# Releasing the slots of a weight ring explicitly, and a stream of its own for the head projections

## The edit

A slot of the ring is now released by a call after the last matmul that reads it, and its next load is issued at that call, up to four groups deep. In pass 2 the projections of q, v and g of an HGRN head, of v and g of a retention head, and the ada tiles leave stream a for a fourth stream, a0. It may run ahead of the head that is being scanned, until the head before last is finalized. Stream a0 has the PSUM bank pj[0] alone, and stream a pj[1] alone; the rope's rotation matmul writes the bank that it was computed from. In the rope the DVE product with the cosine is recorded ahead of the rotation matmul.

```diff
-            def issue_loads(upto):
-                while wstate["issued"] < min(upto, len(wsched)):
+            released = set()
+
+            def issue_loads():
+                while wstate["issued"] < len(wsched):
                     i = wstate["issued"]
+                    if i >= NSLOT and (i - NSLOT) not in released:
+                        break
...
             def next_w(expect):
...
-                issue_loads(i + NSLOT - 1)
+                issue_loads()
+                while wstate["issued"] <= i:
+                    hk = S.hooks.get(threading.get_ident())
...
+                    hk(lambda: -1.0 if can_go() else 1e30)
+                    issue_loads()
                 wstate["used"] += 1
-                return ring[i % NSLOT]
+                return ring[i % NSLOT], i
+
+            def release(i):
+                released.add(i)
+                issue_loads()
...
-            def rope_evac(pb, dst, do_rope, U):
+            def rope_evac(pb, dst, do_rope, U, pr_=None):
...
                 S.op("act", lambda e: e.activation(out=Qt.ap, in_=pb.ap, func=AF.Copy), reads=[pb], writes=[Qt])
-                pr = next_pj()
+                S.op("dve", lambda e: e.tensor_tensor(out=e1.ap, in0=pb.ap, in1=rp[:, 0, :], op=ALU.mult),
+                     reads=[pb, ropeb], writes=[e1])
+                pr = pr_ if pr_ is not None else next_pj()
                 S.op("pe", lambda e: e.matmul(pr.ap, lhsT=rmat_bf.ap, rhs=Qt.ap, start=True, stop=True),
                      reads=[rmat_bf, Qt], writes=[pr])
...
+                def stream_a0(hook):
+                    for h in range(len(heads0)):
+                        gate(hook, lambda: prog["c"] < h - 1)
+                        heads0[h](h)
+                        prog["a0"] = h + 1
+
                 def stream_a(hook):
                     for k in range(n):
                         gate(hook, lambda: prog["b"] < k - 1)
-                        if heads is not None and k % 2 == 0:
+                        if heads0 is not None:
+                            gate(hook, lambda: prog["a0"] < k // 2 + 1)
+                        elif heads is not None and k % 2 == 0:
                             gate(hook, lambda: prog["c"] < k // 2 - 1)
...
+                        def a0_fn(hh_, mh=mh):
+                            mixer, h = mh // 4, mh % 4
+                            Hd = Hs[mh % 2]
+                            ada_some(4, pj[0])
+                            s1, i1 = next_w(("in", 3))
+                            s2, i2 = next_w(("in", 2 if mixer == 0 else 1))
+                            hold[mh] = (s1, i1)
+                            if mixer == 0:
+                                proj(s1, 0, pj[0])
+                                S.op("act", lambda e: e.activation(out=Hd["qF"].ap, in_=pj[0].ap, func=AF.Silu),
+                                     reads=[pj[0]], writes=[Hd["qF"]])
+                                proj(s2, 0, pj[0])
+                                v_evac(pj[0], True, Hd)
+                                proj(s2, 1, pj[0])
+                            else:
+                                proj(s1, 2, pj[0])
+                                v_evac(pj[0], True, Hd)
+                                proj(s2, 0, pj[0])
+                            release(i2)
+                            S.op("act", lambda e: e.activation(out=Hd["sgb"].ap, in_=pj[0].ap, func=AF.Silu),
+                                 reads=[pj[0]], writes=[Hd["sgb"]])
...
                         def a_fn(k, mixer=mixer, h=h, mh=mh, d=d):
                             U, Hd = Us[k % 2], Hs[mh % 2]
-                            if d == 0:
-                                ada_some(4)
...
+                            s1, i1 = hold[mh]
                             if mixer == 0:
-                                pz = next_pj()
-                                proj(hold["s1"], 1 + d, pz)
-                                gate_evac(pz, l, d, h, d == 1, U)
+                                proj(s1, 1 + d, pj[1])
+                                if d == 1:
+                                    release(i1)
+                                gate_evac(pj[1], l, d, h, d == 1, U)
                                 hgrn_prep(Hd["qF"], d == 1, False, U)
                             else:
+                                if d == 0:
+                                    proj(s1, 0, pj[1])
+                                    rope_evac(pj[1], Hd["qF"], not prompt, U, pj[1])
+                                    proj(s1, 1, pj[1])
+                                    release(i1)
+                                    rope_evac(pj[1], Hd["kF"], not prompt, U, pj[1])
                                 ret_prep(Hd, d == 1, l, d, h, False, U)
```

More of the change, by code:

```diff
@@ L477, in next_w, with can_go @@
                 assert wsched[i][0] == expect[0] and wsched[i][3] == expect[1], (i, wsched[i][0], wsched[i][3], expect)
-                issue_loads(i + NSLOT - 1)
+                issue_loads()
+                while wstate["issued"] <= i:
+                    hk = S.hooks.get(threading.get_ident())
+                    assert hk is not None, "weight ring exhausted: a live group was not released"
+                    def can_go():
+                        j = wstate["issued"]
+                        return j > i or j < NSLOT or (j - NSLOT) in released
+                    hk(lambda: -1.0 if can_go() else 1e30)
+                    issue_loads()
                 wstate["used"] += 1
-                return ring[i % NSLOT]
+                return ring[i % NSLOT], i
+            def release(i):
+                released.add(i)
+                issue_loads()
             def wtile(slot, t):
@@ L486, in body, with ada_tile @@
             ada_done = {0: 0, 1: 0}
-            def ada_tile(l, j):
-                slot = next_w(("ada", 1))
+            def ada_tile(l, j, pb_=None):
+                slot, wi = next_w(("ada", 1))
                 wf = slot.ap[:, 0:2048].bitcast(F32)
-                pm = next_pj()
+                pm = pb_ if pb_ is not None else next_pj()
                 for kc in range(KC):
@@ L495, in ada_tile @@
                          reads=[slot, small], writes=[pm], n=64, f=4.0)
+                release(wi)
                 o_ = O_MOD + l * 96 + 2 * j
@@ L508, in ada_tile, with ada_some @@
                                 op0=ALU.add, op1=ALU.mult), reads=[small, par], writes=[small])
-            def ada_some(n):
+            def ada_some(n, pb_=None):
                 for _ in range(n):
@@ L513, in ada_some @@
                         l_, j_ = ada_todo.pop(0)
-                        ada_tile(l_, j_)
+                        ada_tile(l_, j_, pb_)
             def xcols(b, kc):
@@ L725, in rope_evac @@
                 Qt, e1, e2 = U["Qt"], U["e1"], U["e2"]
+                rp = ropeb.ap.rearrange("p (a t) -> p a t", a=2)
                 S.op("act", lambda e: e.activation(out=Qt.ap, in_=pb.ap, func=AF.Copy), reads=[pb], writes=[Qt])
-                pr = next_pj()
+                S.op("dve", lambda e: e.tensor_tensor(out=e1.ap, in0=pb.ap, in1=rp[:, 0, :], op=ALU.mult),
+                     reads=[pb, ropeb], writes=[e1])
+                pr = pr_ if pr_ is not None else next_pj()
                 S.op("pe", lambda e: e.matmul(pr.ap, lhsT=rmat_bf.ap, rhs=Qt.ap, start=True, stop=True),
                      reads=[rmat_bf, Qt], writes=[pr])
-                rp = ropeb.ap.rearrange("p (a t) -> p a t", a=2)
-                S.op("dve", lambda e: e.tensor_tensor(out=e1.ap, in0=pb.ap, in1=rp[:, 0, :], op=ALU.mult),
-                     reads=[pb, ropeb], writes=[e1])
                 S.op("dve", lambda e: e.tensor_tensor(out=e2.ap, in0=pr.ap, in1=rp[:, 1, :], op=ALU.mult),
@@ L762, in body, with run_units @@
             bndb = [[Buf(bnd_d[b, :, mh, :]) for mh in range(8)] for b in range(4)]
-            def run_units(units, heads=None):
-                prog = {"a": 0, "b": 0, "c": 0}
+            def run_units(units, heads=None, heads0=None):
+                prog = {"a": 0, "b": 0, "c": 0, "a0": 0}
                 n = len(units)
@@ L794, in stream_c @@
                         prog["c"] = h + 1
-                S.run_streams([stream_a, stream_b] + ([stream_c] if heads is not None else []))
+                fns = [stream_a, stream_b]
+                if heads is not None:
+                    fns.append(stream_c)
+                if heads0 is not None:
+                    fns.append(stream_a0)
+                S.run_streams(fns)
             def pass1(l):
@@ L809, in a_fn @@
                             U, Hd = Us[k % 2], Hs[k % 2]
-                            slot = next_w(("in", 2))
+                            slot, wi = next_w(("in", 2))
                             pz = next_pj()
@@ L850, in pass2 @@
                     hold = {}
+                    heads0 = []
+                    for mh in range(8):
+                        def a0_fn(hh_, mh=mh):
[19 more added lines that the diff above has]
```

(13 more changed lines are left out.)

## The program it belongs to

```python
def chunk_scan(q, k, v, logf, s0):      # chunks of 64 tokens
    def step(S, blk):
        ...
        o = jnp.einsum("bhts,bhsv->bhtv", A, vc) + jnp.einsum("bhtd,bhdv->bhtv", qc * jnp.exp(bcum), S)
        S = jnp.exp(b_last)[..., 0, :, None] * S + jnp.einsum("bhsd,bhsv->bhdv", kc * jnp.exp(b_last - bcum), vc)
        return S, o
...
proj = h @ p["w_in"]
qa, zf, zb, ia, ga, qb, kb, vb, gb = jnp.split(proj, IN_OFFSETS, axis=-1)
o_a, S_a = bidirectional_scan(silu(qa), k_f, k_b, ia, lg_f, lg_b, s0_h)   # gates from zf, zb
o_a = head_norm(o_a, ...) * silu(ga)
o_b, S_b = bidirectional_scan(rope(qb), rope(kb), rope(kb), vb, gam_f, gam_b, s0_r)
o_b = head_norm(o_b, ...) * silu(gb)
x = x + g_m * (concat(o_a, o_b) @ p["w_out"])
x = x + g_f * ((silu(gate) * up) @ p["w_down"])      # gate, up = split(norm(x) @ w_up)
```

## Where the time went without the edit

| what | value |
|---|---|
| time, median of 2 runs (lowest, highest) | 6197.57 us (6105.71, 6289.44) |
| the profiled execution: its time, its span | 6078.66 us, 6077.5 us |
| busy, share of the span: PE, ACT, DVE, POOL | 61%, 33%, 31%, 17% |
| chain that ended last, by engine | PE 47%, ACT 15%, DVE 14%, issue 11%, POOL 6% |
| L553, projection matmuls 128x512 bf16 | x7168, mean 439 ns |
| PE waits for weights, L493 at the start | 308.7 us, once |
| L658, state update on DVE 128x128, HGRN | x832, mean 347 ns |
| ACT_TABLE_LOAD at 4680.20 and 4687.63 us, around the Silu of q and g | 1.28 us each |

### One profiled run, no edit

One profiled execution on the slowest core, in us unless ns is written; L12 is line 12 of the kernel. 1 busy time (PEld: TensorE's weight loads), 2 busy tenths in 40 slices (PEclk: granted clock), 3 DMA queues, 4 the chain that ended last, 5 costly groups with the idle time before them and its releaser, 6 DMA issues.

```text
span 6077.5 us, 59963 instructions; the slowest of 8 cores (6061.1 to 6077.5 us)
## 1 busy us (share of the span) xinstructions
PE 3689.7 (61%) x18128; PEld 1780.8 (29%) x18128; DVE 1909.9 (31%) x3671; ACT 1998.5 (33%) x2956; POOL 1015.2 (17%) x926
## 2 busy tenths in 40 slices
PE   0067776775575457558558665574584575566557
PEld 0054444532232223223223222232231232222223
DVE  0013333223422332431441544323423422432432
ACT  0022224224323332532432445325314323432431
POOL 0001112202301220320230113202301301310320
PEclk9986666687687668669678776787696687678668
DMA  9933322236138316113014121140131132123013
GB/s 124 138 107 90 90 82 73 90 106 111 39 90 131 61 44 147 41 36 122 33 40 125 47 62 39 49 136 33 33 120 52 34 89 77 35 58 111 29 43 115
DMA packets 141979, 468.25 MB, mean 77 GB/s; under 512 B 14560, under 2 KB 41312, under 8 KB 138464
## 3 DMA queue, kind: packets, MB, share of 16 engines
q1 hardware_dynamic: 135744, 406.74, 22.6%
q0 software_dynamic: 5920, 57.67, 8.3%
HBM read 504.21 MB, written 75.50 MB: 95 GB/s over the span
## 4 chain that ended last, share of the span: by engine, by line
PE 47%; ACT 15%; DVE 14%; issue 11%; POOL 6%; SPq 5%; DMA 1%; another core or an unknown queue 1%; DVEq 1%; ACTq 0%; POOLq 0%
PE pj L553 23%; PE pj L958 6%; DVE ms_s L658 5%; SPq L171 5%; PE pj L493 4%; PE pj L936 3%; ACT ms_s L637 2%; PE pS L640 2%; DVE ms_s L582 2%; PE pA L635 2%; ACT hT_s L546 2%; POOL ms_s L604 1%; DVE ms_s L543 1%; PE pj L533 1%; PE pF L702 1%
## 5 line engine op out<-in xcount | busy, mean ns | idle before, releaser
L553 PE MATMUL pj<-hT_s,ring_s 128*128 128x512 bf16 x7168 | 2078.4, 439 | 296.0 <-ACT hT_s L546 240.6
L553 PEld LDWEIGHTS pj<-hT_s,ring_s 128*128 128x128 bf16 x7168 | 755.2, 109 | 1328.2 <-issue 748.5
L635 PE MATMUL pA<-ident_bf,ms_s 128*128 128x128 bf16 x832 | 138.2, 281 | 674.4 <-DVE ms_s L589 526.2
L493 PE MATMUL pj<-small_s,ring_s 128*128 128x2 f32 x1536 | 325.5, 322 | 335.6 <-DMA ring_s<-ada_w 308.7
L569 POOL TENSOR_SCALAR ms_s<-ms_s,small_s 128x512 f32<-128x512 f32 x104 | 79.8, 768 | 2402.6 <-ACT ms_s L566 2217.8
L493 PEld LDWEIGHTS pj<-small_s,ring_s 128*128 128x128 f32 x1536 | 312.1, 287 | 361.2 <-issue 342.6
L958 PE MATMUL pj<-ms_s,ring_s 128*128 128x512 bf16 x1760 | 381.5, 379 | 12.0 <-DVE ms_s L952 12.0
L658 DVE SCALAR_TENSOR_TENSOR ms_s<-ms_s,pS 128x128 f32<-128x128 f32 x832 | 288.5, 347 | 245.3 <-PE pS L640 166.5
L531 ACT ACTIVATE ms_s<-xT_s 128x512 bf16<-128x512 f32 x248 | 144.5, 622 | 663.3 <-DVE xT_s L960 371.7
L658 DVE SCALAR_TENSOR_TENSOR ms_s<-ms_s,small_s,pS 128x128 f32<-128x128 f32 x832 | 288.3, 346 | 223.2 <-PE pS L640 127.4
L952 DVE TENSOR_TENSOR ms_s<-pj,ms_s 128x512 bf16<-128x512 f32 x220 | 152.1, 691 | 653.6 <-PE pj L553 606.8
(11 more groups left out here) (110 smaller groups left out, 4537.8 us busy)
## 6 DMA issues: line engine op xcount, KB each, us to landing
ring_s<-w_up_b SPq DMA_DIRECT2D x220, 512.0 KB, 3.7
ring_s<-w_in_b SPq DMA_DIRECT2D x80, 768.0 KB, 4.3
ring_s<-w_down_b SPq DMA_DIRECT2D x80, 704.0 KB, 4.2
ring_s<-ada_w SPq DMA_DIRECT2D x96, 512.0 KB, 4.3
ring_s<-w_in_b SPq DMA_DIRECT2D x88, 512.0 KB, 4.8
w_up_b<-w_up POOLq DMA_DIRECT2D x8, 2816.0 KB, 123.3
ring_s<-w_out_b SPq DMA_DIRECT2D x20, 768.0 KB, 4.9
w_down_b<-w_down POOLq DMA_DIRECT2D x16, 704.0 KB, 70.5
```

What stands on the lines that cost most here:

```text
L493: S.op("pe", lambda e: e.matmul(pm.ap[:, 0:2], lhsT=wf[:, kc * 128:(kc + 1) * 128], rhs=sm(O_SC + 2 * kc, 2), start=(kc == 0), stop=(kc == ...
L553: S.op("pe", lambda e: e.matmul(pb.ap, lhsT=w[:, kc * 128:(kc + 1) * 128], rhs=hT_t[:, kc, :], start=(kc == 0), stop=(kc == KC - 1)), read ...
L635: S.op("pe", lambda e: e.transpose(pT_t[:, 4 + j, :], Kh.ap[:, j * 128:(j + 1) * 128], ident_bf.ap), reads=[Kh, ident_bf], writes=[pT], n=128)
```

## Expected

The prediction took the second-pass mixers to be bound by the serial recording of stream a, nothing saturated. 39 us a block over ten blocks gives 390 us, from about 6100 to 5710 us, range 5540 to 5890.

## On the chip

The kernel now needs 1.3% more time.

| | before | after |
|---|---|---|
| median of all runs, us | 6179.14 (10 runs) | 6275.02 (11 runs) |
| lowest run, us | 6074.88 | 6145.32 |
| ratio after/before, 95% interval | | 1.0128 (1.0076 to 1.0179) |

The kernel became 1.3% slower, clear of noise; the forecast was 5710 us, 6.4% less than the 6100 that it started from.

What follows compares the result with a forecast made beforehand.

Steps and rivals of the forecast that it cites:

- deeper weight prefetch: Weight loads of the whole kernel: gives about nothing, since the only long wait for weights is the start-up.
- the HGRN term: HGRN heads in second-pass mixers: q, v, g matmuls run one head ahead in PE's gaps; 41.0 to 35-36 us, 5.5 a head.
- the way to the other side: Rival, mixers: early projections and table loads delay the scan chain, 2 to 3 us lost on 80 heads; 6250 us; slower 0.04.
- The table loads: HGRN heads: q and g Silu, now apart, may each bring a pair of 1.28 us loads; hence 35 to 36 us.
- Retention: Retention heads, 34.1 us each: L611 can come some 8 us sooner after the key evacuation; 5 us a head counted.
- The start of a block: Start of each second-pass mixer block: one bank serializes q, v and g, costing 3 us.
- 39 us: Gain per second-pass mixer block: 4 x 5.5 + 4 x 5 = 42 us, less 3 us for the start.
- The block with the ada tiles: Second-pass block with the ada tiles: may give some more than the 39 us of each block.

## Looking back

### Why the prediction was wrong

**The main cause of the slowdown is one small load held back by the weight ring.** The prediction gave deeper weight prefetch a term of about nothing, since the only long wait for weights was at the start. That was right for the weights and wrong for the queue that they share. SyncE issues the transfers in recorded order. With the explicit release the ring load of the next free slot is recorded at once, and SyncE stands there until PE has read the slot, 52.4 us in block 2 of layer 0. The 64 KB boundary state of the first head is recorded behind it, and so it was asked for 53 us after, not 1 us before, the conversion of the second layer's weights (15.4 MB in that window). It landed 88.4 us later, and the first head's scan waited 79.3 us for it; another 17.8 us were lost in block 1. Before, a single wait of 41.1 us was there. The explicit release alone, on the kernel before, lengthened the ten mixers by 81 us and made 6159.70 us as lowest run against 6074.67; loading that one state ahead of the ring brought the changed kernel to 1.0023 of the kernel before (0.9995 to 1.0051); without the conversions the mixers took 3101 us with the change and 3105 without, on undisturbed cores.

The Trainium skill bears on the long landing: "DMA: Bandwidth & Descriptors", section "Queues, rings and completion order", says that each DMA engine goes round between its queues a packet at a time. The trace agrees: in the 88.4 us in which the state was under way, the conversions' queue (q0) and SyncE's (q1) moved nearly the same number of packets and very different bytes (packets, MB, share of 16 engines):

```profile
q0 software_dynamic: 511, 8.86, 89.5%
q1 hardware_dynamic: 432, 1.38, 8.1%
```

The 1.38 MB are about the 1.28 MB of ring loads issued just ahead of the state and the state itself. Whether the profile's packets are the ones that the page means, no run here shows.

**The step that failed for the missing gain is the HGRN term**, 5.5 us a head. The prediction took a head as 17.3 us to its second gate evacuation and 23.7 to the next head, put the longer step down to the 24 matmuls of q, v and g, and let both come near 17 us, because in a stream of their own the matmuls would fill PE's gaps. Measured were 40.9 us a head instead of 35 to 36. Two things were wrong. Of the 41 us only 4.7 were projection matmuls on the chain, by the trace of the kernel before: most already ran beside the scan. And the moved matmuls did leave stream a, but PE runs in recorded order too, and the scheduler recorded them inside the scan: in one head of the changed kernel 13.4 us of the chain are projection matmuls. PE of the changed kernel in one HGRN head, core 3:

```profile
4257.39 1.49 PE L571 MATMUL pj<-hT_s,ring_s 128*128 128x512 bf16 x3
4258.87 0.26 PE L658 MATMUL pS<-ms_s 64*128 64x128 bf16 x1
4259.06 0.61 PE L571 MATMUL pj<-hT_s,ring_s 128*128 128x512 bf16 x1
4259.60 0.28 PE L658 MATMUL pS<-ms_s 64*128 64x128 bf16 x1
...
4264.82 0.58 PE L571 MATMUL pj<-hT_s,ring_s 128*128 128x512 bf16 x1 [0.60 <-ACT ms_s L894]
4265.34 0.28 PE L658 MATMUL pS<-ms_s 64*128 64x128 bf16 x1
4265.56 3.60 PE L571 MATMUL pj<-hT_s,ring_s 128*128 128x512 bf16 x8
```

The eight pS matmuls, 0.60 us back to back before, now span 4258.87 to 4265.62, 6.8 us, with one projection matmul between each two; one of these waits for the evacuation of q, behind a table load, from the only bank that a0 has, with the last pS matmul behind it. Alternating also costs PE time of its own: a pair takes 0.76 us from start to start, where a projection matmul takes 0.45 in the run of eight and a pS matmul 0.08, all at a granted clock of 0.50. The state update starts only at 4265.73. The code shows why they alternate: the estimate adds 0.08 us to an operation that depends on its own stream's last one, so after each matmul the other stream looks earlier. When the fourth stream was made to yield by 1.0 us, the pS matmuls took 0.61 us again and HGRN heads took 32.4, 42.8 and 32.3 us, with 1.9, 6.8 and 1.0 us of projection matmuls on the chain; their average of 35.8 meets the prediction's 35 to 36 by luck, since no head took that. The mechanism of the gain was there; what was missing is that the moved work must not stand in the way. The prediction had named this as the way to the other side (the "early projections and extra table loads delay the scan chain as much as the long step shrinks"), and gave it little: 8% for a time within 2% of before, which is what was measured, and 4% for slower. That was the misjudgment. Its 6250 us did not come either: the heads came out level, and the 1.3% is the held-back state, which it did not name. It priced the moved matmuls by their own 10 us of PE and never asked between which operations they would be recorded.

**The table loads were named and sized at too little.** The prediction took HGRN heads to 35 or 36 and not 34 us for them. In the changed kernel the chain of one HGRN head holds three loads of 1.28 us (at 4262.79, 4279.07 and 4281.90); in the kernel before it held 0.8 us of one. With Copy, which needs no load, in place of both Silus, an HGRN head fell from 40.8 to 36.8 us with the change and from 40.8 to 39.8 without it; an undisturbed block fell by 18.2 and 6.1 us, so the added loads cost 12.1 us a block. On average over the six undisturbed blocks of the 2048-token sample they added 6.9 us at the start of a block and 10.0 on three HGRN heads, and took 5.2 off the last three retention heads. The Trainium skill, "ScalarE: Activation LUTs", section "What ACT_TABLE_LOAD costs", gives about 1283 ns for the load and 1380 ns more for a drain. The first agrees with this trace (1283 ns); no drain is seen here: the Activate at 4264.08 follows the load at 4262.79 by 1.29 us.

**Retention was right in mechanism.** The prediction let the first product of the key (L611, now L629) come some 8 us sooner after the key's evacuation, 12.6 us before. It came 4.4 us after it, 8.2 sooner:

```profile
4366.34 0.58 ACT L745 ACTIVATE ms_s<-pj 128x512 bf16<-128x512 f32 x1
...
4370.72 1.26 POOL L629 TENSOR_TENSOR ms_s<-ms_s,rcst_s 128x512 bf16<-128x512 f32 x1 [0.20 <-POOL ms_s L753]
```

Predicted were 5 us a head of 34.1; measured were 30.5 and 29.5 us a head, and 13.6 us on three heads. Part of that was luck: with Copy in both kernels the last three retention heads gained 8.5 us on average, 2.8 a head, and 13.7 with Silu. The other 5.2 are table loads that left their chain, which the prediction did not count. And the first retention head took 34.3 us and not 28.5, which gave 5.8 back.

**The start of a block was sized at too little, and for the wrong reason.** The prediction had 3 us for it, because one bank serializes q, v and g. From the norm to the first evacuation it took 53.3 us and not 47.3; on average over the six undisturbed blocks it took 54.7 and 47.5. With Copy in place of Silu it took 46.5 with the change and 46.2 without. So without the loads the single bank costs next to nothing there. The 6 to 7 us come with the table loads, during which the bank is held: in this block PE waits 4.32 us in one piece for q's Silu.

In sum an undisturbed block came out at 304.1 against 304.6 us, where 39 us had been forecast: +6.0 at the start, +3.0 on three HGRN heads, +5.8 on the first retention head, -13.6 on the other three, -1.7 on the rest. The yielding stream gave back 10.6 us, and the added table loads cost 12.1, measured in separate kernels; whether they add up, and where the other 16 or so went, stays open.

The block with the ada tiles was the only one with a clear gain, 14.7 us (382.2 to 367.5), where 39 and some more had been forecast. The prompt block of the second layer, for which the prediction counted the same 39 us, lost 9.1 (281.9 to 291.0); it has no rope, and its retention heads took 26 to 28 us before.

### What to carry to other kernels

Idle time of an in-order engine is no promise that moved work is free: ask where in the recorded order it will stand, and which chain has its next operation behind it. Before deepening a prefetch, list everything that shares its issuing queue; a load that waits for a slot holds back every small load recorded after it, and behind a burst of other traffic a state asked for 50 us late made the scan wait 80 us here. A look only at waits for the prefetched data misses both.

### What the runs showed of the hardware

A 64 KB load that landed in 7.1 us when asked for just before a run of large DRAM-to-DRAM conversions took 88.4 us when asked for some 50 us into it, behind 1.28 MB of loads on its own queue. Placing one such small load ahead of the burst in each block was worth 1% of the whole kernel.

A 128x512 projection matmul alternating with a 64-row matmul into pS took 0.76 us the pair, against 0.45 and 0.08 us in runs of their own kind, at the same granted clock of 0.50. A table load took 1283 ns, all 237 of them, and the next operation started 0.01 us after its end.
